# Four small moves in a hybrid-attention and expert kernel: input halves, fewer clears, expert steps before the second routing, residual in PSUM

### Which function is being tuned?

```python
def first_block(x, mem, ...):
    h = rmsnorm(x, ln_g)
    proj = h @ w_in                                   # 2048 x 6672, split into segments
    out_a = gmlp_spatial_gating(g_u, g_v, ...) * silu(g_z)
    o = gated_delta_rule(q, k, v, g, beta)            # chunked; a triangular solve in each chunk
    out_b = rmsnorm(o, dn_norm_g) * silu(d_z)
    m = rmsnorm(mem, mem_norm_g)
    mk, mv = split(m @ w_mem_kv)                      # 2048 x 1024
    out_c = cross_attention(c_q, mk, mv) * silu(c_z)
    return rmsnorm(x + concat(out_a, out_b, out_c) @ w_out, final_g)

def second_block(x, ...):
    x = x + hybrid_mixer(rms_norm(x, norm_mix_gain), ...)
    h = rms_norm(x, norm_ffn_gain)
    x = x + peer_ffn(h, w_query, sub_keys, expert_u, expert_v)
    return rms_norm(x, norm_final_gain)

def peer_ffn(h, w_query, sub_keys, expert_u, expert_v):
    # 8 query heads; for each token and head the best 16 of 128 * 128 experts
    s1, i1 = top_k(scores[:, :, 0], 16); s2, i2 = top_k(scores[:, :, 1], 16)
    top_score, pos = top_k(all_pairs(s1, s2), 16)
    gates = softmax(top_score)
    act = gelu(einsum('thkd,td->thk', expert_u[ids], h))
    return einsum('thk,thkd->td', gates * act, expert_v[ids])
```

### Which lines change?

X is loaded as two halves, the first ahead of unit 3 of `w_kv` and the second behind it, and units 4 and 5 are queued ahead of the constants. ScalarE's squares of the second half of X wait on a semaphore of their own. The four clearing matmuls ahead of level 1's products in the inversion are gone. VectorE routes head 1 after expert step 3 instead of before step 0, and ScalarE takes the exponentials of head 1's gates there, with a table load. TensorE puts x3 into `expert_ps` by a matmul with the identity ahead of the expert steps; the sum of squares and the last scaling then read `expert_ps`, and VectorE's addition of x3 is gone.

```diff
--- before.py
+++ after.py
@@ -54,6 +54,7 @@
 
 PAIR = OWN // 2
 STEPS = 2 * PAIR
+ROUTE_AFTER = 3
 
 PARTS = 3
 
@@ -498,17 +499,19 @@
             load(ap["w_kv"], U_KV, 0, 1)
             load(ap["w_kv"], U_KV, 0, 2)
             sp.dma_start(cst[:, 0:ONES + 1, :], ap["consts"][:, 0:ONES + 1, :]).then_inc(sg("ones_in"), 16)
-            sp.dma_start(X[:], ap["x"]).then_inc(ends_io, 16)
+            sp.dma_start(X[:, 0:HALF, :], ap["x"][:, 0:HALF, :]).then_inc(ends_io, 16)
             load(ap["w_kv"], U_KV, 0, 3)
+            sp.dma_start(X[:, HALF:, :], ap["x"][:, HALF:, :]).then_inc(sg("x_late"), 16)
+            load(ap["w_kv"], U_KV, 1, 0)
+            load(ap["w_kv"], U_KV, 1, 1)
             sp.dma_start(cst[:, ONES + 1:, :], ap["consts"][:, ONES + 1:, :]).then_inc(cst_in, 16)
             sp.dma_start(cw[:], ap["conv"]).then_inc(cst_in, 16)
             sp.dma_start(wab[:], ap["w_abf"]).then_inc(cst_in, 16)
             sp.dma_start(small[:, 0:1], ap["dn_g"]).then_inc(cst_in, 16)
             sp.dma_start(small[:, 1:9], ap["gmlp_ln"]).then_inc(cst_in, 16)
             sp.dma_start(small[:, 16:48], ap["head_rows"]).then_inc(cst_in, 16)
-            for i in range(1, KV_UNITS // RING):
-                for j in range(RING):
-                    load(ap["w_kv"], U_KV, i, j)
+            load(ap["w_kv"], U_KV, 1, 2)
+            load(ap["w_kv"], U_KV, 1, 3)
             stream(ap["w_in"], 28, U_IN)
 
             sp.wait_ge(sg("cross_mm"), 3)
@@ -808,7 +811,7 @@
                 norm_squares(N_MEM, mem_in, [(mem_ld[q], 16) for q in range(4)], mem_sq, qs)
 
             def x_squares(qs):
-                norm_squares(N_X, X, [(ends_io, 16)] * 4, T16, qs)
+                norm_squares(N_X, X, [(ends_io, 16), (ends_io, 16), (sg("x_late"), 16), (sg("x_late"), 16)], T16, qs)
 
             def upper_x(q0):
                 for q in range(q0, q0 + 2):
@@ -1064,8 +1067,8 @@
 
             def own_root(src, n, sums):
 
-                act.wait_ge(src, n)
-                act.activation(spare[:, 0:COLS], (x3, result)[n - 1][:], ACT.Square, accum_out=sumsq[:, n - 1:n]).then_inc(sg("own_sq"), 1)
+                act.wait_ge(src, (1, STEPS)[n - 1])
+                act.activation(spare[:, 0:COLS], (x3[:], expert_ps)[n - 1], ACT.Square, accum_out=sumsq[:, n - 1:n]).then_inc(sg("own_sq"), 1)
                 act.wait_ge(sg("own_sum"), n)
                 step(act.activation(root[:, n - 1:n], sums, ACT.Ln, scale=1.0 / D, bias=eps))
                 act.activation(root[:, n - 1:n], root[:, n - 1:n], ACT.Exp, scale=-0.5).then_inc(sg("own_root"), 1)
@@ -1076,12 +1079,17 @@
             for n in range(PARTS):
                 for j in range(BLOCKS):
                     act.dma_start(stacked[n * OWN:(n + 1) * OWN, j, :], parts[n][j * OWN:(j + 1) * OWN, :]).then_inc(sg("stacked"), 16)
+            def gate_weights(head):
+
+                act.wait_ge(sg("gate_arg"), head + 1)
+                act.activation(gates[:, head, :], gates[:, head, :], ACT.Exp, accum_out=gsum[:, head:head + 1]).then_inc(sg("gate_exp"), 1)
+
             for head in range(QUERY_HEADS):
                 half = slice(2 * head, 2 * head + 2)
                 act.wait_ge(sg("score_mm"), head + 1)
                 act.activation(scores[:, half].rearrange("p a n -> p (a n)"), score_ps[head][:, 0:2 * P], ACT.Copy).then_inc(sg("scores_in"), 1)
-                act.wait_ge(sg("gate_arg"), head + 1)
-                act.activation(gates[:, head, :], gates[:, head, :], ACT.Exp, accum_out=gsum[:, head:head + 1]).then_inc(sg("gate_exp"), 1)
+                if head == 0:
+                    gate_weights(0)
             act.wait_ge(sg("gated_zero"), 1)
             for t in range(STEPS):
 
@@ -1089,8 +1097,11 @@
                 step(act.activation(acts[:, t:t + 1], dots[:, 2 * t:2 * t + 1], ACT.Gelu_apprx_tanh, bias=dots[:, 2 * t + 1:2 * t + 2]))
 
                 act.activation(gated[:, t, t % PAIR::PAIR], gates_s[:, t, :], ACT.Copy, scale=acts[:, t:t + 1]).then_inc(sg("gated"), 1)
+                if t == ROUTE_AFTER:
+                    logs_and_exponentials()
+                    gate_weights(1)
             logs_and_exponentials()
-            own_root(sg("own_x"), 2, last_sum_ps)
+            own_root(sg("expert_mm"), 2, last_sum_ps)
 
 
         @block.vector
@@ -1693,7 +1704,8 @@
                 dve.tensor_copy(pq_tok[:, cols], query_ps[head][:, 0:COLS // QUERY_HEADS]).then_inc(sg("turn_ready"), 1)
                 dve.wait_ge(sg("turned"), T_KEYS + head)
                 dve.tensor_copy(flat(pq_t)[:, cols], turn_ps[:, cols]).then_inc(sg("turn_kept"), 1)
-                route(head)
+                if head == 0:
+                    route(0)
 
             for t in range(STEPS):
                 dve.wait_ge(u_in[t % OWN_SLOTS], 16 * (t // OWN_SLOTS + 1))
@@ -1705,12 +1717,12 @@
                     cols = slice(half * 2 * COLS, (half + 1) * 2 * COLS)
                     dve.scalar_tensor_tensor(spare[:], u_rows[t % OWN_SLOTS][:, cols], 1.0, spread_ps[n % 3].rearrange("p b n -> p (b n)"),
                                              ALU.mult, ALU.mult, accum_out=dots[:, n:n + 1]).then_inc(sg("dotted"), 1)
+                if t == ROUTE_AFTER:
+                    route(1)
 
             dve.wait_ge(sg("expert_mm"), STEPS)
-            dve.tensor_tensor(result[:], expert_ps, x3[:], ALU.add).then_inc(sg("own_x"), 1)
-            dve.wait_ge(sg("own_x"), 2)
             dve.wait_ge(sg("own_root"), 2)
-            dve.scalar_tensor_tensor(result[:], result[:], root[:, 1:2], gain_out[:], ALU.mult, ALU.mult).then_inc(sg("result"), 1)
+            dve.scalar_tensor_tensor(result[:], expert_ps, root[:, 1:2], gain_out[:], ALU.mult, ALU.mult).then_inc(sg("result"), 1)
 
 
         @block.tensor
@@ -1995,8 +2007,6 @@
                     if lev < LEVELS - 1:
                         pe.wait_ge(sg("inv_a"), lev * 4 + (g - 3))
                     pe.wait_ge(sg("inv_pt"), lev * 4 + (g - 3))
-                    if lev == 1:
-                        clear(ps[:, g, :], False)
                     for n in range(4 * g, 4 * g + 4):
                         if lev < LEVELS - 1:
                             z = diagonal_blocks(ps[:, g, :], n, lev_a, pt)
@@ -2377,6 +2387,9 @@
 
             pe.wait_ge(sg("stacked"), 16 * PARTS * BLOCKS)
             spread(0)
+            pe.wait_ge(sg("own_x"), 1)
+            pe.wait_ge(sg("turn_kept"), T_KEYS2)
+            mm(expert_ps, ident, x3[:], True, False)
             for t in range(STEPS):
                 if t + 1 < STEPS:
                     spread(t + 1)
@@ -2384,7 +2397,7 @@
                 pe.wait_ge(sg("gated"), t + 1)
                 for j in range(BLOCKS):
                     z = mm(expert_ps[j * OWN:(j + 1) * OWN], gated[:, t, :], v_rows[t % RING][:, j * COLS:(j + 1) * COLS],
-                           t == 0, t == STEPS - 1)
+                           False, t == STEPS - 1)
                 z.then_inc(sg("expert_mm"), 1)
             pe.wait_ge(sg("own_sq"), 2)
             mm(last_sum_ps, same_token[:], sumsq[:, 1:2]).then_inc(sg("own_sum"), 1)
```

### Where does the old version spend its time?

The page is one execution under the profiler, slowest core; times in us unless marked ns, Lnnn a source line. Parts: engine busy times, 40 slices in busy tenths (PEclk is TensorE's granted clock), DMA queues, the critical chain, the costliest instruction groups (busy, mean ns, idle before and its releaser), DMA issues.

```text
span 1090.1 us, 17239 instructions; the slowest of 8 cores (1084.3 to 1090.1 us)
## 1 busy us (share of the span) xinstructions
PE 897.7 (82%) x7500; PEld 638.1 (59%) x7500; DVE 390.2 (36%) x647; ACT 345.4 (32%) x534; POOL 466.1 (43%) x248
## 2 busy tenths in 40 slices
PE   5999999999999989999998999955656635656555
PEld 5999999999999979887774654440001211101100
DVE  5552002114365857444352331000102166343443
ACT  6553366347366523643432221300000001000011
POOL 1798779688878736276660100000000024323320
PEclk9999999999999989999998999975555667555655
DMA  9955445565754330799999999899999999999996
GB/s 276 307 193 187 163 155 187 167 207 171 228 200 159 134 117 17 248 319 339 342 346 335 340 345 334 299 320 347 347 328 344 353 332 314 338 343 336 339 337 248
DMA packets 43018, 292.70 MB, mean 269 GB/s; under 512 B 5808, under 2 KB 6848, under 8 KB 8128
## 3 DMA queue, kind: packets, MB, share of 16 engines
q1 hardware_dynamic: 32832, 221.99, 60.2%
q0 software_dynamic: 9216, 67.11, 18.0%
q10 hardware_dynamic: 896, 2.51, 0.8%
HBM read 290.92 MB, written 0.28 MB: 267 GB/s over the span
## 4 chain that ended last, share of the span: by engine, by line
PE 56%; DMA 31%; DVE 5%; ACT 3%; POOL 2%; issue 2%; another core or an unknown queue 1%; SPq 0%; POOLq 0%; DVEq 0%; ACTq 0%
PE banks L1719 54%; DMA wown<-in_w_own 14%; DMA v_rows<-in_expert_v,expert 14%; DMA raw<-in_w_kv 3%; PE banks L1802 2%; POOL wlo L603 2%; ACT whi L697 0%; DVE spare L1706 0%; DVE lev_a L1359 0%; DVE ycv L1308 0%; ACT odn_rs L983 0%; ACT odn_rs L984 0%; DVE at__91 L1358 0%; ACT vb L957 0%
## 5 line engine op out<-in xcount | busy, mean ns | idle before, releaser
L603 POOL TENSOR_TENSOR wlo<-raw,whi 128x1024 fp32r<-128x1024 f32 x148 | 368.5, 2509 | 127.7 <-ACT whi L697 127.4
L697 ACT ACTIVATE whi<-raw 128x1024 fp32r<-128x1024 f32 x152 | 158.4, 1057 | 165.0 <-PE banks L1719 155.0
L654 POOL DMA_INDIRECT u_rows<-in_expert_u,expert x32 | 30.2, 943 | 341.4 <-DVE expert L1681 254.8
L1719 PE MATMUL banks<-xhi,whi 128*128 128x256 f32 x1088 | 151.5, 282 | 0.1
L1719 PE MATMUL banks<-xhi,wlo 128*128 128x256 f32 x1088 | 148.2, 278 | 1.2 <-POOL wlo L603 1.2
L1719 PE MATMUL banks<-xlo,whi 128*128 128x256 f32 x1088 | 147.8, 278 | 0.1
L1719 PEld LDWEIGHTS banks<-xhi,whi 128*128 128x128 f32 x1088 | 136.0, 188 | 12.5 <-issue 11.8
L1719 PEld LDWEIGHTS banks<-xhi,wlo 128*128 128x128 f32 x1088 | 135.3, 188 | 1.8 <-POOL wlo L603 1.8
L1719 PEld LDWEIGHTS banks<-xlo,whi 128*128 128x128 f32 x1088 | 135.3, 188 | 0.3 <-DVE xlo L1453 0.3
L1719 PE MATMUL banks<-v_rows,gated 128*32 128x512 f32 x256 | 56.5, 972 | 75.6 <-DMA v_rows<-in_expert_v,expert 72.5
L1706 DVE SCALAR_TENSOR_TENSOR spare<-u_rows,banks 128x1024 f32<-128x1024 f32 x64 | 78.1, 1221 | 103.3 <-DMA u_rows<-in_expert_u,expert 57.9
(11 more groups left out here) (374 smaller groups left out, 1065.5 us busy)
## 6 DMA issues: line engine op xcount, KB each, us to landing
wown<-in_w_own SPq DMA_DIRECT2D x128, 1024.0 KB, 16.8
raw<-in_w_in SPq DMA_DIRECT2D x52, 1024.0 KB, 6.0
raw<-in_w_out SPq DMA_DIRECT2D x16, 1024.0 KB, 13.3
raw<-in_w_kv SPq DMA_DIRECT2D x8, 1024.0 KB, 17.1
mem_in<-in_mem SPq DMA_DIRECT2D x4, 512.0 KB, 10.3
X<-in_x SPq DMA_DIRECT2D x1, 2048.0 KB, 23.7
dec<-rows ACTq DMA_DIRECT2D x1, 1024.0 KB, 6.4
lev_a<-rows ACTq DMA_DIRECT2D x1, 1024.0 KB, 14.0
```

The costliest lines, as they stand in the source:

```text
L603: pool.tensor_tensor(wlo[:, at_half, :, :], raw[:, u % RING, h * HALF:(h + 1) * HALF, :], whi[:, at_half, :, :].bitcast(F32), ALU.subtract ...
L654: pool.indirect_dma_start(rows[:], None, ap[table], bass.IndirectOffsetOnAxis(ap=expert[:, t:t + 1], axis=0)).then_inc(done, 16)
L697: act.activation(whi[:, h if u0 >= U_OUT else (2 * j + h) % 4, :, :], raw[:, j, h * HALF:(h + 1) * HALF, :], ACT.Copy).then_inc(hi_ready, 1)
L1719: return nc.tensor.matmul(o, lhsT, rhs, start=start, stop=stop, **k)
```

### How long did it take before?

| | |
|---|---|
| median of 3 runs | 1094.1 us (1093.61 to 1094.54) |
| the profiled execution's own time | 1093.18 us |
| its span, slowest core / all cores | 1090.1 us / 1084.3 to 1090.1 us |
| PE busy | 897.7 us (82%) |
| POOL busy | 466.1 us (43%) |
| DVE busy | 390.2 us (36%) |
| ACT busy | 345.4 us (32%) |
| DMA | 292.70 MB, mean 269 GB/s |
| chain that ended last, by engine | PE 56%, DMA 31%, DVE 5%, ACT 3%, POOL 2% |
| largest links of it | PE matmuls 54%, DMA of `w_own` 14%, DMA of `expert_v` rows 14%, DMA of `w_kv` 3% |

### What was expected?

The prediction took load order to hold TensorE at the start and DMA, near 338 GB/s, to bound the expert stage. Its terms, 2.9 + 2.4 + 0.7 = 6.0 us, gave about 1088.0 us, range 1085.0 to 1091.6.

### What happened to the run time?

Faster: a run takes 0.61% less time than it did.

| | before | after |
|---|---|---|
| median | 1094.09 us (1093.61 to 1094.54, 4 runs) | 1087.55 us (1086.33 to 1088.57, 4 runs) |
| ratio to before | | 0.9939 (95% interval 0.9924 to 0.9955) |
| span of the slowest core, profiled execution | 1090.1 us | 1086.7 us |
| mean span of the eight cores, profiled execution | 1086.9 us | 1083.3 us |
| mean span of the cores in the four executions timed | | 1083.3, 1081.3, 1080.6, 1082.1 us |

A forecast was written before the change was run, and what follows sets the result against it.

The forecast's parts named there:

- The start: First loads: TensorE's idle time between 31.81 and 43.65 us, waiting for units 3 and 4, can go; 2.9 us.
- The lead would reach the end: After the start: TensorE stays dense and later loads wait for buffers its progress frees, so the 2.9 us reaches the end.
- The expert stage: Around the first refill gather: transfers lacking in two slices, 0.5 and 1.9 us, are won by moving head 1's routing; 2.4 us.
- Routing inside the loop would not drain the gathers: Behind expert step 3: up to eight megabytes in flight outlast the routing; otherwise up to about 11 us shows, 1099.1 us; slower 0.05.
- The end: After the last expert matmul: VectorE's addition of x3, 0.69 us, leaves the path; 0.7 us with its hand-over.
- The clears: Clearing matmuls dropped ahead of the inversion's level 1 products: not counted in the forecast.
- The sum: Whole kernel: start, expert stage and end added, 2.9 + 2.4 + 0.7 = 6.0 us, so about 1088.0 us.

### Why was the prediction right in time, and which term was too large?

The main cause of the 6.5 us is the order of the first loads. With that order alone the spans fell by 2.3 ± 1.2 us on one chip (3.3 ± 0.7 us without one pair of cores far above the others) and by 4.6 ± 0.9 us on another, against 5.0 us for the whole change; the moved routing alone gave 0.8 ± 0.7 us, and x3 in PSUM with the dropped clears 1.3 ± 0.6 us.

**The start, said to be worth 2.9 us.** The argument was that TensorE waited for units 3 and 4 of the first weight matrix because X and the constants were queued ahead of them, and that these pauses, 2.9 us by the spacing of the matmul groups, would go. They went: TensorE is busy for 16.00 of the 16 us from 28 to 44 on all eight cores, where it was busy for 14.39 in the mean. The number came from one core, core 4. Its first product with X comes 2.4 us earlier, that of the mean of the cores 2.0 us: 1.6 us of idle time, and the rest seems to be groups that were stretched. In the timed spans the move is worth 3.8 ± 0.7 us, somewhat more than the milestone shows; where the difference lies isn't settled.

**The lead would reach the end.** A long stage bound by the loads of `w_own` lies between, and it might have taken the lead back. It did not: after the whole change the lead is 2.0 us at the first product with X, 2.2 us at the inversion and 2.0 us at the first gather. The reason given, that later loads wait for buffers which TensorE's progress frees, fits this, but wasn't tried by itself.

**The expert stage, said to be worth 2.4 us, was mis-sized.** From first gather to last dot product the cores took 200.4 us before and 199.3 us after, in the mean, and the move of the routing alone won 0.8 ± 0.7 us of span. Over the profiles of all the kernels that were run, the seven with the second routing ahead of the loop have 200.5 us and the four with it inside 199.2 us: 1.1 to 1.3 us instead of 2.4. The pause of 14 us in GpSimd's gathers was real, and on core 4 it shrank to 2.6 us, while one of 11 us came up inside the loop, where enough gathers are in flight. What was wrong was its price, read from the transfers of one core that lacked against 338 GB/s. Two cores before, 4 and 5, each counted from its own start (the last two columns are DMA share and GB/s):

```profile
core 4: us, PE busy (x) PEld busy (x) DVE busy (x) ACT busy (x) POOL busy (x), PEclk, DMA share, GB/s
...
896.00:900.00 4.00, 0.26 (x1) 0.13 (x2) 3.58 (x14) 0.00 (x0) 0.00 (x0) 0.50 1.00 418
```

```profile
core 5: us, PE busy (x) PEld busy (x) DVE busy (x) ACT busy (x) POOL busy (x), PEclk, DMA share, GB/s
...
896.00:900.00 4.00, 1.89 (x9) 0.25 (x10) 2.46 (x4) 2.47 (x5) 2.80 (x3) 0.50 0.52 137
```

While core 5 has run out of gathers and moves 137 GB/s, core 4 moves 418, well above its usual 338. The other pairs show the same at that place: 203 beside 385 on cores 3 and 2, 221 beside 375 on cores 0 and 1, and 172 beside 389 on cores 7 and 6. The times of two cores are tied only by the start of each, so they can be some us apart; that high and low stand side by side in all four pairs speaks for the reading. A part of what one core leaves free is thus used by its neighbour, which comes to its own pause further ahead; the pair as a whole moved 555 GB/s in that window where some 670 are usual, 115 less, while core 5 by itself fell by 201. That this sharing is the whole reason for the smaller gain was read from the traces and not tried by itself. The Trainium skill, HBM Reference, section "Specifications (TRN2)", says that the two cores of a domain share its bandwidth, about 716 GB/s, and that a core streaming alone gets about 425; the trace agrees, with 418 GB/s beside a neighbour that has little to load, and for a pair with twice the 339 GB/s that each core moved from 920 to 1060 us.

**Routing inside the loop would not drain the gathers.** This was the strongest way to a slower kernel, priced at 1099.1 us. It did not come about. After the whole change, core 4 while VectorE routes head 1:

```profile
904.00:908.00 4.00, 0.77 (x2) 0.00 (x0) 3.69 (x28) 1.00 (x4) 0.61 (x1) 0.50 0.98 340
908.00:912.00 4.00, 2.90 (x10) 0.33 (x10) 3.69 (x15) 0.71 (x1) 0.00 (x0) 0.50 1.00 348
```

VectorE is busy with the routing for 3.69 of 4 us, and DMA at a share of 0.98 to 1.00. Eight gathers of 1 MB were in flight on this core at 903.7 us, which at some 340 GB/s is work for more than 20 us, and the routing took 10.9; five had not landed at its end.

**The end, said to be worth 0.7 us.** From the last expert matmul to the store it took 3.53 us and takes 2.82 us, in the mean of the cores: 0.7 us. The clears were put at nothing. Without them the products of the inversion's first level take 2.09 us instead of 3.79, but of these 1.7 us only 0.1 us is left at the end of the stage (30.25 us before, 30.13 after), in which four cores had a lower granted clock after (0.89 to 0.94, against 0.89 on one core before). Where the clock stayed at 1.00 the stage is 0.9 us shorter over the profiles of all kernels, so this term was small but not nothing.

**The sum.** The prediction had 6.0 us (1088.1 us), and 6.5 were measured. That they come so near is in part luck. The time lay 3.1 us above the longest span in the profiled execution before and 1.8 us after, and the runs show no cause in the kernels for these 1.3 us. Between the two profiled executions the mean span fell by 3.6 us: 2.0 us up to the first gather, 0.9 us from there to the last expert matmul (206.4 to 205.5 us) and 0.7 us at the end. Against the mean of four executions after it is 5.0 us. So the expert stage is worth about half of its estimate, the end what was said, and the start between 2.0 us by the traces and 3.8 us by the timed spans, around its 2.9.

### What carries over to other kernels?

Look at what stands in the queue ahead of the next tile that the busiest engine needs: an operand of a later product and a block of constants cost 2 to 4 us here by lying ahead of the weights. Work of 11 us can be put inside a loop bound by transfers where the loads in flight last longer than that; here it stood behind the first four steps, with eight gathers in flight, and no other place was tried. A gap in one core's transfers isn't worth its length times the rate: look at what the neighbour moved in it, and take the mean over the cores from an event of each, not one core's slices.

### What did the runs show of the hardware?

Before the change a core moved 375 to 418 GB/s in 4 us in which its neighbour had paused at 137 to 221, and every core moved 338 to 340 GB/s from 920 to 1060 us, before and after; cores 0 and 1, 2 and 3, 4 and 5, and 6 and 7 stand in this relation. The sums of the pairs, 555 to 596 GB/s in the pause against some 678 later, show how much is lost. With the routing put back into the changed kernel, three of the four pairs showed it again (420 beside 197, 395 beside 205, 369 beside 195).
